# Conv bias as a fifth matmul, ylb's product on GpSimd, relative bias ahead of the roots, ten gate slots

## The diff under test

What it does:

- The conv bias becomes a fifth matmul in front of the four taps: weights cbm hold the bf16 bias in row 0 and its rounding rest in row 32, the moving operand is a column of ones, read 512 times with step zero. ACT's copy to xcb becomes Copy without a bias, and DVE's L825 no longer adds the bias; it adds the one instead, and GpSimd's add (L1043) is gone, with the semaphore s_tp. DVE makes cbm with two operations on one partition, ahead of the third x evacuation.
- ylb = hh * gg moves from DVE to GpSimd, at the same lag of 7 steps, between its two normalisations.
- The relative bias stands in steps 20, 24, ..., 48 instead of 24, 26, ..., 38. The root stands in steps 5, 9, 13, ...
- Ten gate slots instead of eight; three tap weight slots instead of eight.
- The first loads on GpSimd's queue: w_l of channel 1 behind the first normalisation, two of eight slices of each gate weight behind the second; w_l of channel 2 and the other slices in step 3. PE waits for the gate weights at their first use (step 2; the rest from step 18), not ahead of the loop.

```diff
-NXA, NW1, NAA, NA2, NGG, NHH, NYL, NWL = 4, 6, 6, 8, 8, 3, 3, 3
+NXA, NW1, NAA, NA2, NGG, NHH, NYL, NWL, NDG = 4, 6, 6, 8, 10, 3, 3, 3, 3
@@ bias_in
-    return (u - 24) // 2 if u in range(24, 40, 2) else None
+    return (u - 20) // 4 if u in range(20, 52, 4) else None
@@ tensor_recurrence
-        pe.wait_ge(d_misc, 64)
+        pe.wait_ge(d_misc, 80)
...
-        pe.wait_ge(d_wgate, 32)
...
+                pe.wait_ge(d_wgate, 32 if c < 2 else 64)
                 pe.wait_ge(s_xcb, n + 1)
...
                 if n >= 2:
                     pe.wait_ge(s_w1, n - 1)
+                pe.wait_ge(s_cbm, 4)
+                pe.matmul(ps[:, n % 2, :], cbm[:, c, :], ones[:].to_broadcast([128, TL]), start=True, stop=False)
                 for j in range(4):
                     o = tg * TL + 1 + j
-                    m = pe.matmul(ps[:, n % 2, :], dgw[:, c, j, :], xl[c % 2][:, o:o + TL], start=(j == 0), stop=(j == 3))
+                    m = pe.matmul(ps[:, n % 2, :], dgw[:, c % NDG, j, :], xl[c % 2][:, o:o + TL], start=False, stop=(j == 3))
@@ scalar_recurrence
-                act.activation(out=xcb[:, n1 % 2, :], in_=ps[:, n1 % 2, :], func=AF.Identity, bias=col(cvec, CV_CB + UNITS[n1][0])).then_inc(s_xcb, 1)
+                act.activation(out=xcb[:, n1 % 2, :], in_=ps[:, n1 % 2, :], func=AF.Copy).then_inc(s_xcb, 1)
@@ vector_recurrence
+        v.wait_ge(s_cbm, 2)
+        v.tensor_copy(out=cbm[0:1, :, :], in_=cbr[:].rearrange("p (a b) -> p a b", a=8)).then_inc(s_cbm, 1)
+        v.wait_ge(s_cbm, 3)
+        v.tensor_tensor(out=cbm[32:33, :, :], in0=cbr[:].rearrange("p (a b) -> p a b", a=8), in1=cbm[0:1, :, :], op=ALU.subtract).then_inc(s_cbm, 1)
         for tb in range(2, 4):
             keep_turn(tb)
...
-                v.wait_ge(s_tp, n + 1)
+                v.wait_ge(s_ti, n + 1)
                 v.wait_ge(s_xcb, n + 1)
-                v.scalar_tensor_tensor(out=w1[:, n % NW1, :], in0=ps[:, n % 2, :], scalar=col(cvec, CV_CB + UNITS[n][0]), in1=w1[:, n % NW1, :],
+                v.scalar_tensor_tensor(out=w1[:, n % NW1, :], in0=w1[:, n % NW1, :], scalar=1.0, in1=ps[:, n % 2, :],
                                        op0=ALU.add, op1=ALU.mult).then_inc(s_w1, 1)
...
-                v.tensor_tensor(out=ylb[:, n % NYL, :], in0=hh[:, n % NHH, :], in1=gg[:, n % NGG, :], op=ALU.mult).then_inc(s_ylb, 1)
@@ gpsimd_recurrence
         load_wl(0)
+        g.wait_ge(s_mh, 1)
+        normalise(0)
         load_wl(1)
-        g.dma_start(out=wrg[:], in_=wrg_d).then_inc(d_wgate, 16)
-        g.dma_start(out=wig[:], in_=wig_d).then_inc(d_wgate, 16)
...
+        normalise(1)
+        g.dma_start(out=wrg[:, 0:2, :], in_=wrg_d[:, 0:2, :]).then_inc(d_wgate, 16)
+        g.dma_start(out=wig[:, 0:2, :], in_=wig_d[:, 0:2, :]).then_inc(d_wgate, 16)
+        for tb in range(2, 6):
             normalise(tb)
-        load_wl(2)
-        for u in range(NU + GATE_LAG):
+        for u in range(NU + POST_LAG):
             if u < 13:
                 normalise(6 + 2 * u)
-            n = u - GATE_LAG
+            n = u - POST_LAG
             if n >= 0:
-                g.wait_ge(s_ti, n + 1)
-                g.tensor_scalar(out=w1[:, n % NW1, :], in0=w1[:, n % NW1, :], scalar1=1.0, scalar2=1.0, op0=ALU.mult, op1=ALU.add).then_inc(s_tp, 1)
+                g.wait_ge(s_scan, n + 1)
+                g.wait_ge(s_gg, n + 1)
+                if n >= NYL:
+                    g.wait_ge(d_ylb[n % NYL], 16 * (n // NYL))
+                g.tensor_tensor(out=ylb[:, n % NYL, :], in0=hh[:, n % NHH, :], in1=gg[:, n % NGG, :], op=ALU.mult).then_inc(s_ylb, 1)
             if u < 13:
                 normalise(7 + 2 * u)
+            if u == 3:
+                load_wl(2)
+                g.dma_start(out=wrg[:, 2:8, :], in_=wrg_d[:, 2:8, :]).then_inc(d_wgate, 16)
+                g.dma_start(out=wig[:, 2:8, :], in_=wig_d[:, 2:8, :]).then_inc(d_wgate, 16)
```

More of the change, by code:

```diff
@@ L299, in build @@
     qkg_d = dram("qkg", [128, 256], F32, "ExternalInput")
+    cb_d = dram("conv_b", [1, 1024], F32, "ExternalInput")
     relb_d = dram("relb", [32, 8], F32, "ExternalInput")
@@ L331, in build @@
     gg = sb("gg", [128, NGG, TL], F32)
+    hh_at = sb.at
     hh = sb("hh", [128, NHH, TL], F32)
@@ L337, in build @@
     wig = sb("wig", [128, 8, 128], BF16)
-    dgw = sb("dgw", [128, 8, 4, 128], BF16)
+    dgw = sb("dgw", [128, NDG, 4, 128], BF16)
     sqj = sb("sqj", [128, D], BF16)
+    cbm = sb("cbm", [128, 8, 128], BF16)
+    ones = sb("ones", [128, 1], BF16)
     xa_at = sb.at
@@ L349, in build @@
     lprod = sb("lprod", [128, 128], F32)
+    sb = Arena(nc, hh_at)
+    cbr = sb("cbr", [1, 1024], F32)
     sb = Arena(nc, xa_at)
@@ L398, in build @@
     s_ss, s_ms, s_rstd, s_xn, s_xtr, s_xev = (sem(n) for n in ("s_ss", "s_ms", "s_rstd", "s_xn", "s_xtr", "s_xev"))
-    s_dgw, s_tp, s_pxl, s_pgl, s_pcv, s_pr, s_pi = (sem(n) for n in ("s_dgw", "s_tp", "s_pxl", "s_pgl", "s_pcv", "s_pr", "s_pi"))
+    s_dgw, s_cbm, s_pxl, s_pgl, s_pcv, s_pr, s_pi = (sem(n) for n in ("s_dgw", "s_cbm", "s_pxl", "s_pgl", "s_pcv", "s_pr", "s_pi"))
     s_exl, s_xcb, s_tg, s_tr, s_ti, s_aa, s_a2, s_root = (sem(n) for n in ("s_exl", "s_xcb", "s_tg", "s_tr", "s_ti", "s_aa", "s_a2", "s_root"))
@@ L654, in scalar_engine @@
         act.dma_start(out=qkg[:], in_=qkg_d).then_inc(d_misc, 16)
+        act.dma_start(out=cbr[:], in_=cb_d).then_inc(d_misc, 16)
         scalar_recurrence(act)
@@ L763, in vector_engine @@
         v.memset(gain[:, 128:256], 1.0).then_inc(s_dve, 1)
+        v.memset(ones[:], 1.0).then_inc(s_cbm, 1)
+        v.memset(cbm[:], 0.0).then_inc(s_cbm, 1)
         for i in range(2):
@@ L795, in taps @@
         def taps(c):
+            if c >= NDG:
+                v.wait_ge(s_pcv, UNIT_AT[(c - NDG, NTG - 1)] + 1)
             for j in range(4):
-                v.tensor_scalar(out=dgw[:, c, j, :], in0=ident, scalar1=col(cvec, CV_CW + c * 4 + j), scalar2=None, op0=ALU.mult).then_inc(s_dgw, 1)
+                v.tensor_scalar(out=dgw[:, c % NDG, j, :], in0=ident, scalar1=col(cvec, CV_CW + c * 4 + j), scalar2=None, op0=ALU.mult).then_inc(s_dgw, 1)
         for tb in range(2):
             keep_turn(tb)
-        v.wait_ge(d_misc, 64)
+        v.wait_ge(d_misc, 80)
         v.tensor_tensor(out=lprod[:, 0:64], in0=lamv[:, 0:64], in1=lamv[:, 64:128], op=ALU.mult).then_inc(s_dve, 1)
@@ L861, in vector_recurrence @@
                                          initial=hh[:, p_ % NHH, TL - 1:TL], op0=ALU.mult, op1=ALU.add).then_inc(s_scan, 1)
-                v.wait_ge(s_scan, n + 1)
-                v.wait_ge(s_gg, n + 1)
-                if n >= NYL:
-                    v.wait_ge(d_ylb[n % NYL], 16 * (n // NYL))
-                v.tensor_tensor(out=ylb[:, n % NYL, :], in0=hh[:, n % NHH, :], in1=gg[:, n % NGG, :], op=ALU.mult).then_inc(s_ylb, 1)
         lru_stored(v)
@@ L1029, in gpsimd_recurrence @@
         load_wl(0)
+        g.wait_ge(s_mh, 1)
+        normalise(0)
         load_wl(1)
-        g.dma_start(out=wrg[:], in_=wrg_d).then_inc(d_wgate, 16)
-        g.dma_start(out=wig[:], in_=wig_d).then_inc(d_wgate, 16)
-        g.wait_ge(s_mh, 1)
-        for tb in range(6):
+        normalise(1)
+        g.dma_start(out=wrg[:, 0:2, :], in_=wrg_d[:, 0:2, :]).then_inc(d_wgate, 16)
+        g.dma_start(out=wig[:, 0:2, :], in_=wig_d[:, 0:2, :]).then_inc(d_wgate, 16)
+        for tb in range(2, 6):
             normalise(tb)
-        load_wl(2)
-        for u in range(NU + GATE_LAG):
+        for u in range(NU + POST_LAG):
             if u < 13:
                 normalise(6 + 2 * u)
-            n = u - GATE_LAG
+            n = u - POST_LAG
             if n >= 0:
-                g.wait_ge(s_ti, n + 1)
-                g.tensor_scalar(out=w1[:, n % NW1, :], in0=w1[:, n % NW1, :], scalar1=1.0, scalar2=1.0, op0=ALU.mult, op1=ALU.add).then_inc(s_tp, 1)
+                g.wait_ge(s_scan, n + 1)
[3 more added lines that the diff above has]
+                g.tensor_tensor(out=ylb[:, n % NYL, :], in0=hh[:, n % NHH, :], in1=gg[:, n % NGG, :], op=ALU.mult).then_inc(s_ylb, 1)
             if u < 13:
                 normalise(7 + 2 * u)
+            if u == 3:
+                load_wl(2)
+                g.dma_start(out=wrg[:, 2:8, :], in_=wrg_d[:, 2:8, :]).then_inc(d_wgate, 16)
+                g.dma_start(out=wig[:, 2:8, :], in_=wig_d[:, 2:8, :]).then_inc(d_wgate, 16)
             if u < NU:
@@ L1241, in _prep_shared @@
         "cvec": cvec,
+        "conv_b": f(inp["conv_b"])[0:1],
         "lamv": lamv,
```

## The program it belongs to

```python
z = einsum("bsd,de->bse", rms_norm(x, norm_gain), w_in)
xc = causal_depthwise_conv(x_lru, conv_w, conv_b)     # width 4, y + b
r  = sigmoid(xc @ w_r + b_r)                          # 8 blocks of 128
ig = sigmoid(xc @ w_i + b_i)
log_a = -8 * r * softplus(-lam);  a = exp(log_a)
u = sqrt(-expm1(2 * log_a)) * (ig * xc)
h[t] = a[t] * h[t-1] + u[t]                           # associative_scan
y_lru = h * silu(g_lru)
```

## The kernel as it stood

| | |
|---|---|
| times of the runs shown | 2393.0, 2240.42, 2236.86 us; median 2240.42 |
| profiled execution | 2237.43 us; span of its slowest core (core 1) 2235.5 us |
| spans of the 8 cores | 2219.9 to 2235.5 us |
| busy share of the span | PE 89%, weight loads 61%, ACT 66%, DVE 55%, POOL 26% |

### Its profile

How to read it: one execution, slowest core, us unless ns; L and a number is a source line. 1 busy time by engine, 2 the same in 40 slices (tenths; PEclk the granted TensorE clock), 3 DMA queues, 4 the chain that set the end, 5 groups by cost and what they waited for, 6 DMA issues and landing times.

```text
span 2235.5 us, 63437 instructions; the slowest of 8 cores (2219.9 to 2235.5 us)
## 1 busy us (share of the span) xinstructions
PE 1992.1 (89%) x20370; PEld 1357.0 (61%) x20370; DVE 1236.7 (55%) x3115; ACT 1466.8 (66%) x1813; POOL 590.1 (26%) x991
## 2 busy tenths in 40 slices
PE   5879888867899999999999999999999998898999
PEld 3443333325677777777777777777777775554444
DVE  3567777775566556555656656655655564432111
ACT  3757777761477787777777777778777778673000
POOL 4442112113333323323233333232322323210000
PEclk8979989978999999999999999999999999899999
DMA  8323113002200200110020020020000004313665
GB/s 169 107 88 60 31 29 49 25 27 25 20 7 9 27 7 8 18 18 9 8 26 9 8 27 7 9 27 7 8 8 8 8 8 120 113 55 109 230 225 194
DMA packets 116546, 108.91 MB, mean 49 GB/s; under 512 B 55139, under 2 KB 101644, under 8 KB 116236
## 3 DMA queue, kind: packets, MB, share of 16 engines
q1 hardware_dynamic: 60720, 75.18, 10.9%
q0 software_dynamic: 51248, 15.21, 6.6%
q10 hardware_dynamic: 4268, 14.47, 1.6%
HBM read 86.47 MB, written 33.57 MB: 54 GB/s over the span
## 4 chain that ended last, share of the span: by engine, by line
PE 68%; issue 11%; DVE 11%; ACT 6%; DMA 1%; POOL 1%; DVEq 1%; ACTq 0%; POOLq 0%; SPq 0%
PE ps L592 22%; PE ps L539 14%; PE ps L571 10%; PE ps L633 10%; PE ps L472 7%; ACT pt L744 3%; PE ps L521 2%; DVE accs L936 1%; PE ps L466 1%; DVE hh L860 1%; DMA wig<-w_ig 1%; PE ps L550 1%; DVE ot L948 1%; DVE w L849 1%; DVE junk L956 1%
## 5 line engine op out<-in xcount | busy, mean ns | idle before, releaser
L744 ACT ACTIVATE pt<-ps 128x1024 bf16<-128x1024 f32 (+1 forms) x1088 | 1024.7, 1001 | 279.7 <-PE ps L571 272.3
L592 PE MATMUL ps<-Vb,pt 128*128 128x129 bf16 x8448 | 569.3, 221 | 29.5 <-DVE pt L882 17.6
L592 PEld LDWEIGHTS ps<-Vb,pt 128*128 128x128 bf16 x8448 | 491.5, 98 | 131.4 <-issue 129.5
L539 PE MATMUL ps<-wh,xT 128*128 128x256 bf16 x4096 | 529.3, 275 | 40.7 <-DVE qk L912 19.5
L539 PEld LDWEIGHTS ps<-wh,xT 128*128 128x128 bf16 x4096 | 379.4, 98 | 100.3 <-issue 60.7
L571 PE MATMUL ps<-qk 64*128 64x256 bf16 (+1 forms) x4352 | 353.7, 270 | 60.6 <-ACT pt L744 58.3
L472 PE MATMUL ps<-xT,wl 128*128 128x512 bf16 x1024 | 261.8, 411 | 27.9 <-ACT eb L717 14.3
L571 PEld LDWEIGHTS ps<-qk 64*128 64x128 bf16 x4352 | 157.8, 94 | 204.2 <-issue 166.2
L1070 POOL TENSOR_TENSOR zst<-zst,mh 128x8 f32<-128x8 f32 x128 | 213.7, 1670 | 27.2 <-POOL zst L1066 26.9
L472 PEld LDWEIGHTS ps<-xT,wl 128*128 128x128 bf16 x1024 | 106.3, 105 | 167.5 <-issue 66.9
L912 DVE COPY qk<-ps 128x512 bf16<-128x512 bf16 x128 | 54.2, 423 | 204.1 <-PE ps L550 199.6
(11 more groups left out here) (89 smaller groups left out, 2084.5 us busy)
## 6 DMA issues: line engine op xcount, KB each, us to landing
xa<-x SPq DMA_DIRECT2D x32, 512.0 KB, 4.9
xres<-x SPq DMA_DIRECT2D x32, 512.0 KB, 8.2
out<-ores ACTq DMA_DIRECT2D x27, 512.0 KB, 6.8
...
mixscr<-yat SPq DMA_DIRECT2D x128, 64.0 KB, 1.6
...
```

What stands on the lines that cost most here:

```text
L539: m = pe.matmul(ps[:, bank, t * 256:(t + 1) * 256], xT[:, k, (2 * p + t) * 128:(2 * p + t + 1) * 128], wh[h % 2][:, k, w0:w0 + 256], start ...
L592: m = pe.matmul(ps[:, 4 + j, c * 129:c * 129 + 129], p_[:, c, o:o + 128], Vb[h % 2][:, 2 * ks + kbl, 0:129], start=(first and kbl == 0 and ...
L744: act.activation(out=pt[g % NPT][:, :, 0:w], in_=ps[:, b:b + 2, 0:w], func=AF.Exp).then_inc(s_exp, 1)
```

## Timing with the edit

Change in run time: -1.4%.

The changed kernel takes 2205.06 us (median of 4, 2203.51 to 2208.67), the kernel before 2238.64. The ratio is 0.9862, 95% interval 0.9848 to 0.9876: 1.4% faster, no difference at two per cent. In some executions of every kernel here the cores of one die, or of both, ran longer at a lower granted clock; ratios leave out the slowest of these, and where two cores of a profiled execution ran so (the add back, no fifth matmul, idle matmuls in the kernel before) I read the other six. The forecast was 2211 us, 26.2 us under the old profiled execution of 2237.43. The new profiled execution took 2205.56, so 31.9 us went.

What follows compares the result with a forecast made beforehand. Only the first 508 us could move, bounded in turn by a weight load, a latency loop, VectorE's loop and square-root periods. Terms -8.4 -3.7 +2 -6.3 +0.9 -8 -2.7 gave -26.2: 2237.4 to 2211 us, range 2190 to 2232.

Steps and rivals of the forecast that it cites:

- First weights, -8.4: Start: with fewer early weight loads, the first projection begins at 25.6 instead of 34.06 us, saving 8.4 us.
- burst: Step 3: four weight transfers moved there delay x tiles and normalisations, costing 2 us (0 to 6).
- Rival D: Start: x tiles and w_l share busy DMA engines, so half of the 8.4 us stays; 2216 us, chance 0.10.
- GpSimd's add, -3.7: Steps 3 to 6: dropping the add and shortening L825 saves 0.92 us in each of four steps.
- ylb to GpSimd, -6.3: Steps 7 to 13: VectorE's loop loses the product, 0.9 us a step; on GpSimd it is barely hidden.
- rival B: Steps 3 to 13: product, store, x load and normalisation close a ring, giving 2 instead of 8 us; 2217 us, chance 0.17.
- rival C: Fifth matmul: its step-zero operand is read slowly, adding 31 us over 48 steps; 2242 us, chance 0.05.
- Relative bias, 5.7: Root periods, steps 17 to 61: new places free the bank before the root; eleven periods take 264.3 instead of 270.0 us.
- The clock, 2.3: Root periods: less PE idle time lets the slowest core keep the higher clock in one or two more, saving 2.3 us.
- Rival A: Root periods: all eleven keep the higher clock on the slowest core, 17 us more gain; 2194 us, chance 0.20.
- The end, -2.7: From 475 us: earlier last root and faster scans, less GpSimd's last product and slowed operations, save 2.7 us (1 to 5).
- The 1728 us behind: The stretch from 508 us on: instructions, queues and buffers stay, so the change does not move its time.

Runs made afterwards that it cites:

- the add back: GpSimd's add of one restored, on top of the changed kernel with the product (ylb) back on VectorE: ratio to the kernel before 1.0001.
- no fifth matmul: The changed kernel without the conv bias matmul, so the bias is left out of the result: ratio to the kernel before 0.9912.
- idle matmuls in the kernel before: The kernel before plus eight idle matmuls ahead of PE's wait for xcb in steps 19, 23, ..., 63, nothing else: ratio 1.0055.
- the run with the loads moved: The changed kernel with SyncE's two x loads one step earlier, no longer behind the store of the product: 2196.4 us, ratio 0.9815.
- idle matmuls to reach A: The changed kernel plus eight overwritten matmuls ahead of PE's wait for xcb in steps 19, 23, ..., 63: 2199.5 us, ratio 0.9839.

## Review

### Why the prediction came out as it did

The result, 2205.1, lies in the range, 6 us under the forecast. Several terms were off, in both directions, and that the sum came so near is in part luck: twice an error had a second one beside it that took most of it back.

- **First weights, -8.4.** The first projection gained 7.1 on the slowest core; it fell 1.3 us later than 25.6 since it also stands behind the bias table's matmuls (25.57 to 26.94), which I had left out; VectorE's two new operations cost the 2.0 us given to them or a little less (1.6). Undone, the loads cost 6.0 us by root 13. So the loads and their burst together (-8.4 + 2) were priced right, each of them too high: the burst took some 0.4 us and not 2. Rival D, half of it lost, falls.
- **GpSimd's add, -3.7.** The size for steps 3 to 6 was right (3.2). The step that failed is that I put the add at nothing in steps 7 to 13. There the add stood in POOL's queue behind a normalisation; these steps were worth 4.5 us. In the eleven root periods it cost another 4.4 in all; for them the prediction had 0.59 a period, as L825's lateness, under the fifth matmul.
- **ylb to GpSimd, -6.3.** It gave 1.9 us by root 13. "Hidden, barely" was wrong: the normalisation ahead of the product waits for an x tile whose load stands behind the last store. The mechanism is rival B's, and the run with the loads moved shows it. Rival B's price (2 instead of 8 us for steps 3 to 13) was wrong too, since the add's term was missing beside it. Its condition, a product of 2.5 us or more, came from setting the ring against a VectorE loop of 11.0 us. That loop was the wrong measure: 11.0 was the old 11.9 less the product, with the add and the lower clock still in it (0.81 on core 1), and with the ring gone a step takes 8.03 us. A ring of 9.8 to 11.3 us decides against that with a product of 1.28 us, and even with one of no length. The misses in the add and in this term nearly cancel up to step 17. The means of the root there show it: 194.5 us before, 187.0 with the add and VectorE's product kept, 179.4 with the add gone, 176.0 with all of the change, so 7.5, 7.6 and 3.4; of the 7.5 the loads are 6.2 (182.2 with them undone). The rest of the move's 10 us came later, 3.5 of it in the root periods, for which the prediction had nothing.
- **Fifth matmul.** 0.216 us, as priced; rival C is out by the trace. Its cost beside ACT was priced 0.5 us a period, and 0.4 shows in the short ones. That it holds the clock was not foreseen.
- **Relative bias, 5.7.** Undone, 5.8 us in the mean, with the clock's share in it. Periods at the lower level are 24.2 us, forecast 24.15.
- **The clock, 2.3.** The term that was mis-sized most. I gave the slowest core one or two more periods at the higher level; core 2 has seven of eleven, and the root stretch lost 16.1 us instead of 8 between the two cores compared, 10.3 in the mean of the eight. Rival A had all eleven: the truth lies between, and it took idle matmuls to reach A. Its objection, the loss behind 2.66 us in step 14, holds for 2.35 us mostly and for 1.91 us only in some periods. The step behind this term, that less idle time of PE in a period is what keeps the level, is too simple: with the add back PE idled more in a period, and the level was kept in 80 of 88.
- **Slots: nothing.** Right for the gate slots; the three tap slots were not tried alone.
- **The end, -2.7.** -3.0. The last root moved up 1.9 us against that of step 61 (mean of the cores; 2 forecast), and the scans behind it follow at 2.79 us, for which I had taken 2.8. The slowing of one operation was larger than the 1.06 of the earlier trace rows (1.58 and 1.89), but of the last steps only the scan has it. The Trainium skill (SBUF — State Buffer, "Who interferes with whom") has a VectorE instruction with two SBUF inputs wait out a GpSimd instruction that reads SBUF; the trace agrees for L866 and the scan, and L847, with PSUM as one input, kept 0.68 us inside GpSimd's product of 103.10.
- **The 1728 us behind.** "The change puts nothing into it" holds for the instructions, not for the time: +6.0 us on this pair of cores, +3.3 in the mean. The cores of the kernel before span 1726.4 to 1732.0 among themselves. Gate slots are excluded. The kernel before with idle matmuls, which has the old instructions there, has 1729.9, 2.0 above the kernel before; all others have 1729.9 to 1735.5. Why stays open, and so does how much of the 3.3 us belongs to the change.
